# Holding back the issue of weight loads so that at most 3 MB are on their way

## What was changed

Ahead of issuing unit n, SyncE also waits until an earlier unit has landed. Which one is worked out when the program is built: going back from n, the units that together with it make no more than 3 MB (`UNDER_WAY`, in float32 words for one partition) may be under way, and the one before them must have landed. For units of 1 MB it is unit n - 3. Order, places and sizes of the units are as before. The activations and other inputs aren't counted.

```diff
+UNDER_WAY = 3 * W2
+
+
+def landed_before():
+
+
+    out = []
+    for n in range(len(UNITS)):
+        words, k = 0, n
+        while k >= 0 and words + UNITS[k][2] <= UNDER_WAY:
+            words += UNITS[k][2]
+            k -= 1
+        out.append(k)
+    return out
+
+
+LANDED_BEFORE = landed_before()
...
                 elif at >= SLOTS:
 
                     sp.wait_ge(x_lo, KT // 2)
+                if LANDED_BEFORE[n] >= 0:
+
+                    sp.wait_ge(*unit_ready(*UNITS[LANDED_BEFORE[n]][:2]))
                 src = weights[UNIT_AT[n]:UNIT_AT[n + 1]].rearrange("(p w) -> p w", p=P)
                 sp.dma_start(place(n), src).then_inc(w_in[at], 16)
```

## The program it belongs to

```python
def reference(x, mem, w_in, ...):
    # x (1, 512, 1024), mem (1, 256, 1024), D_FF = 2816
    mix = hybrid_mixer(x, w_in, ...)         # z = x @ w_in (1024 x 8192); three branches, gates
    x = layer_norm(ALPHA * x + mix, ...)
    xa = memory_cross_attention(x, mem, w_q, w_k, w_v, w_o)
    x = layer_norm(ALPHA * x + xa, ...)
    ff = (jax.nn.silu(x @ w_gate) * (x @ w_up)) @ w_down
    x = layer_norm(ALPHA * x + ff, ...)
    return x

def hybrid_mixer(x, ...):
    z = x @ w_in + b_in
    z_pool, z_lru, z_b, z_c, z_h, z_gate = jnp.split(z, SPLIT_POINTS, axis=-1)
    y_pool = multiscale_pool(z_pool, pool_w, pool_scale)
    y_lru = rg_lru(z_lru, ...) @ lru_w_out   # a recurrence over all tokens
    y_conv = gated_short_conv(z_b, z_c, z_h, sconv_w, sconv_w_out)
    gates = jax.nn.sigmoid(z_gate).reshape(bsz, s, N_BRANCH, D_MODEL)
    merged = gates[:, :, 0] * y_pool + gates[:, :, 1] * y_lru + gates[:, :, 2] * y_conv
    return merged @ w_mix_out
```

## The kernel as it stood

| | before |
|---|---|
| median of 2 runs | 329.8 us (329.77 to 329.83) |
| the profiled execution's own time | 328.1 us |
| its span, slowest core (all: 325.7 to 326.6) | 326.6 us |
| mean granted TensorE clock, cores 0 to 3 / cores 4 to 7 | 0.984 / 0.899 |
| TensorE busy | 305.5 us (94%) |
| VectorE, ScalarE, GpSimd busy | 121.8, 111.6, 22.0 us |
| DMA queue of SyncE | 101.4 MB, 92.9% of 16 engines' span |
| SyncE's waits for free slots, in total | 164 us |

### Its profile

One profiled execution on the slowest core, in us unless ns is written; L12 is line 12 of the kernel. 1 busy time (PEld: TensorE's weight loads), 2 busy tenths in 40 slices (PEclk: granted clock), 3 DMA queues, 4 the chain that ended last, 5 costly groups with the idle time before them and its releaser, 6 DMA issues.

```text
span 326.6 us, 4005 instructions; the slowest of 8 cores (325.7 to 326.6 us)
## 1 busy us (share of the span) xinstructions
PE 305.5 (94%) x1370; PEld 145.9 (45%) x1370; DVE 121.8 (37%) x209; ACT 111.6 (34%) x160; POOL 22.0 (7%) x23
## 2 busy tenths in 40 slices
PE   1789999999999999999999999999999999999892
PEld 1446443526266646343434348676343333443231
DVE  2668648667546558768212122110040000000003
ACT  3520556884857373697102122201130100120000
POOL 0079800000000000000000000000000000000000
PEclk9899999999999999999998888888857888888886
DMA  6999999999999999999999999999999999999931
GB/s 159 305 334 330 337 335 335 334 331 329 331 329 337 337 325 342 336 338 330 335 333 344 331 336 336 339 343 326 345 337 331 339 341 323 334 334 347 326 131 32
DMA packets 16531, 103.52 MB, mean 317 GB/s; under 512 B 1888, under 2 KB 2400, under 8 KB 5760
## 3 DMA queue, kind: packets, MB, share of 16 engines
q1 hardware_dynamic: 15856, 101.40, 92.9%
q0 software_dynamic: 288, 1.57, 1.4%
q10 hardware_dynamic: 368, 0.30, 0.4%
HBM read 103.00 MB, written 0.26 MB: 316 GB/s over the span
## 4 chain that ended last, share of the span: by engine, by line
PE 74%; DMA 14%; ACT 4%; DVE 3%; issue 2%; SPq 1%; DVEq 0%; ACTq 0%
PE ps L443 35%; DMA ring<-weights 14%; PE ps L548 12%; PE ps L457 5%; PE ps L560 5%; PE ps L690 3%; PE ps L721 3%; PE ps L705 3%; PE ps L469 2%; PE ps L488 2%; PE ps L531 2%; PE ps L475 1%; DVE stats L1190 1%; DVE w_l L999 1%; SPq L371 1%
## 5 line engine op out<-in xcount | busy, mean ns | idle before, releaser
L443 PE MATMUL ps<-ring,x_t 128*64 128x512 f32 (+1 forms) x192 | 48.3, 670 | 0.7 <-DVE x_t L1214 0.7
L443 PE MATMUL ps<-ring,x_near 128*64 128x512 f32 x176 | 41.5, 601 | 0.0
L443 PEld LDWEIGHTS ps<-ring,x_t 128*64 128x64 f32 x192 | 16.9, 160 | 29.9 <-issue 29.9
L443 PEld LDWEIGHTS ps<-ring,x_near 128*64 128x64 f32 x176 | 11.2, 136 | 26.2 <-issue 26.2
L1073 DVE SCALAR_TENSOR_TENSOR v<-zl,par,v 128x512 f32<-128x512 f32 x24 | 20.8, 866 | 3.1 <-ACT v L826 1.5
L548 PE MATMUL ps<-x_h,w_h 128*128 128x512 f32 x64 | 17.9, 414 | 2.9 <-DVE x_l L1050 2.0
L1258 DVE TENSOR_TENSOR hid<-ps,silu 128x512 f32<-128x512 f32 (+1 forms) x3 | 1.9, 647 | 47.1 <-PE ps L443 47.1
L1190 DVE BATCH_NORM_STATS2 stats<-ps 128x6 f32<-128x512 f32 x3 | 2.1, 700 | 44.6 <-PE ps L775 27.2
L785 ACT ACTIVATE w_h<-ring 128x1024 fp32r<-128x1024 f32 x8 | 8.5, 1058 | 29.6 <-DMA ring<-weights 17.0
L548 PE MATMUL ps<-x_l,w_h 128*128 128x512 f32 x64 | 17.4, 407 | 0.0
L548 PE MATMUL ps<-x_h,w_l 128*128 128x512 f32 x64 | 17.3, 406 | 0.0
(11 more groups left out here) (209 smaller groups left out, 409.2 us busy)
## 6 DMA issues: line engine op xcount, KB each, us to landing
ring<-weights SPq DMA_DIRECT2D x69, 1024.0 KB, 27.7
late_ring<-weights SPq DMA_DIRECT2D x12, 1024.0 KB, 26.2
ring<-weights SPq DMA_DIRECT2D x8, 768.0 KB, 22.3
ring<-weights SPq DMA_DIRECT2D x9, 512.0 KB, 28.8
early_ring<-weights SPq DMA_DIRECT2D x2, 1024.0 KB, 30.0
x_raw<-x_window SPq DMA_DIRECT2D x4, 416.0 KB, 10.4
mem<-mem_rows POOLq DMA_DIRECT2D x1, 1024.0 KB, 11.8
rate<-rate_w SPq DMA_DIRECT2D x1, 512.0 KB, 16.4
```

The costliest lines, as they stand in the source:

```text
L443: ins = nc.tensor.matmul(ps[half * T:(half + 1) * T, bank, 0:w], stationary(2 * u + k2), src[:, at:at + w], start=start and k2 == 0, stop= ...
```

## Expected

The prediction took the weight stream as the bound: about 312 us to its end plus 14 us for products and last norm; the sum of 329.8 us plus about 1 us for engines taking turns gave 330.8 us, range 327 to 338 us.

## Measured

Change in run time: +1.4%.

| | before | with the change |
|---|---|---|
| median | 329.8 us (328.6 to 330.9, 10 runs) | 333.9 us (332.7 to 337.5, 11 runs) |
| ratio, 95% interval | | 1.0139, 1.0105 to 1.0173 |
| span, slowest core (all cores) | 326.6 us (325.7 to 326.6) | 332.6 us (326.7 to 332.6) |
| mean span of the 8 cores | 326.1 us | 329.4 us |
| DMA queue of SyncE | 101.4 MB, 92.9% | 101.4 MB, 93.7% |

The change costs 1.4%, 4.1 us. The cap does what it says: a unit now lands 9.5 us after its issue, where 27.7 us were shown in the earlier trace rows. These are the same lines of the page of the kernel with the change (queue, and DMA issues with KB each and us to landing).

The account below looks back on a forecast made before the run.

Parts of the forecast that it names:

- the side: Whole kernel: slightly slower, 330.8 us against 329.8 us; chance 0.75 of staying within 2%, 0.20 of slower by over 2%.
- What bounds the kernel: From 20 us to 300 us: the stream of weights sets the time, DMA share 0.99 to 1.00 at 331 to 337 GB/s.
- Its picture of the end: End of the weight stream: 101.4 MB at 335 GB/s take 303 us, with a start of 5 to 8 us about 312 us.
- The tail behind the last landing: After the weight stream's end: products and the last norm add 14 us.
- That TensorE's speed doesn't set the end: End of the kernel: both dies end together despite mean clocks of 0.98 and 0.90, so TensorE's speed doesn't set it.
- That SyncE's new waits lie off the path: SyncE's issuing: it no longer blocks in a full queue, which lies off the path; waits for free slots don't grow.
- That 2 MB stay queued behind each landing: At each landing that releases an issue: 2 MB still queued, 6.0 us of transfer against 2.8 us of latency, margin 3 us.
- The term for engines that take turns: Along the weight stream: about 1 us added because DMA engines take turns at being the slowest.
- fast engines to idle now and then: DMA engines at landings: some microseconds apart, so fast ones may idle; the slowest, which sets the end, keeps its 2 MB.

## Review

### Why the prediction was right about the side and short on the size

**What bounds the kernel: right where the kernel before took 329.8 us.** The prediction named the stream of weights. There, with the change, the last weights land at 320.8 us on the mean core instead of 317.3, and the mean span grows from 326.1 to 329.4 us with them. Its picture of the end was loose, though: it took 312 us for the end of the stream, but on the slowest core of before the last four units, 2 MB, landed after that, the last of them at 317.3 us. The tail behind the last landing is about 9 us on the mean core, not 14, and didn't change. That TensorE's speed doesn't set the end held for these executions, in which the two dies ended together. It didn't hold where the kernel before took 325.3 us: there the cores of the kernel before with a clock of 0.90 had a mean span of 323.4 us and those with about 0.98 one of 321.5 us, and in traces taken there (with a cap of 6 MB, and with at least 2 MB kept) the chain of the slowest core was TensorE's for 84%.

**That SyncE's new waits lie off the path: right.** SyncE waits 260 us for landings, but with the cap at 6 MB, the same instruction in the same place, the ratio to the kernel before was 0.9996 (0.9970 to 1.0023), and with the same waits under a rule that keeps at least 2 MB queued it was 0.9994 (0.9972 to 1.0015).

**That 2 MB stay queued behind each landing: wrong, and this is the main cause of the loss.** The prediction read the rule for rows of 1 MB units. Eight units of the first part are 512 KB. A unit of 1 MB may go only if it and those under way make no more than 3 MB; with one 512 KB unit among them the rule fits only 2.5 MB, and 1.5 MB stay behind the landing. This holds for 13 of the first 37 units. At 335 GB/s 1.5 MB are 4.7 us of transfer, and 2 MB are 6.3 us (the prediction put 6.0). The rates fell where those units are: by 3.5% from 20 to 120 us, by 1.1% after. Where the change cost 0.46% (0.25 to 0.66), capping only the first part cost 0.67% (0.44 to 0.91), only the second part 0.02% (-0.19 to 0.22), and rounding the rule the other way, so that at least 2 MB stay queued, -0.06% (-0.28 to 0.15). It was shown only there. Where the change cost 1.4% the same cause is inferred from the place of the loss, and over a third of the missing bytes, 0.67 of 1.83 MB, is in the second part, where nearly all units had their 2 MB; what took those is open.

**The term for engines that take turns: too small.** The prediction gave 1 us; the loss was 4.1 us, with 5.5 us lost in the stream and 2.0 us given back at its end, on the mean core. In the profiled execution the slowest core's span rose more than the mean one, because the cores no longer end within 0.9 us of each other but within 5.9 us. The gain at the end is real and was not in the sum: engines held together finish together. Of the bytes that were left at 300 us, the last came 3.5 us later than at 335 GB/s before, and 1.5 us later with the change.

**How it is lost: not as forecast.** The prediction expected fast engines to idle now and then. Under a cap of 2 MB they do: 29.3 us without a packet for the mean engine, and the kernel took 13% longer. Under 3 MB that time is 3.7 us, as before (3.9). The 8 KB packets took 410 ns instead of 394 in the first part. Why a packet takes longer when the queue behind it is short stays open. Plain arithmetic doesn't explain it for the mean landing: from the landing that is waited for to the first packet of the next issue the traces show about 1.1 us, from the last packet to its landing about 0.35 us, and the engines are 2 us apart on average. That makes 3.5 us, against 4.7 us of transfer in 1.5 MB; only where the engines are over 3 us apart (the widest was 4.6 us) would the first of them run dry. A wait for work could be counted into a packet's duration: those over 1.2 us doubled in the first part, from 0.47% to 0.97% of the packets, and carry 6 of the added 16 ns. More contention between engines that are closer together isn't excluded, but with 2 MB kept behind a landing the spread was 2.9 us, near the 2.1 us of the change beside it, and the packets were at 389 ns. Nor does the trace put the loss at the 13 issues alone. In the 5 us around them the change, measured beside, moved 320 GB/s, and around the other issues of the first part 333; with 2 MB kept it was 332 and 341 around the same units.

**What stays open on the size.** The change cost 1.4% where the kernel before took 329.8 us, and 0.46% where it took 325.3 us. A part of the difference may be that in the second case TensorE ended last on the cores with a clock of 0.90, whose mean span grew by 0.5 us (323.4 to 323.9 us). But the cores with a clock of about 0.98, where the stream ended last, lost only 0.9 us there too (321.5 to 322.4 us), against 3.3 us of the mean span in the first case. Where memory gives the stream less, a queue that is too short may cost more; that is a guess, and two points don't show it.

### What to carry to other kernels

A stream held back by "at most X on their way" is limited by what is left when a landing is seen, not by X: work that out unit by unit, since a unit of another size makes a rule on bytes round down. Write the rule the other way, as the least that must stay queued; here 2 MB, 6.3 us at 335 GB/s, was enough and 1.5 MB was not, with engines 2 to 3 us apart. Look at more than the slowest core: where another engine ends last on it, it doesn't show what the stream lost. And a DMA share of 1.00 doesn't say that the stream is whole: compare GB/s of the same stretch.

### What the runs showed of the hardware that had not been expected

- The 16 engines of one queue drift apart when nothing holds them: the spread of one unit's landings grew from 3.6 us at 20 to 40 us to 7.0 us at 280 to 300 us. The rate doesn't fall with it (332 GB/s from 20 to 120 us, 336 from 120 to 300 us) until the end of the stream, where the last weights land 3.5 us later than at the full rate.
- The cost of a short queue has a steep edge. At caps of 6, 3 and 2 MB the ratios were 0.9996, 1.0046 to 1.0139, and 1.133.
- A long queue holds up the engine that issues. In the kernel before, over all cores, no issue of a unit on SyncE took more than 1.2 us while less than 6 MB were on their way; with 8 MB or more on their way 84% of them did take over 1 us, the longest 8.4 us (8.2 us on the slowest core). With the cap at 3 MB the longest took 0.9 us.
- From the start of an issue on SyncE to the first packet of it, with nothing queued ahead, the trace shows 1.0 us (issue of the parameters at 1.07 us, first packet at 2.08 us), 0.6 us after the issue instruction ended. From the last packet of a unit to its last landing it shows about 0.35 us. The Trainium skill, "DMA: Bandwidth & Descriptors", section "Specifications", gives about 0.6 us to the first byte for DMAs issued from SyncE. Counted from the end of the issue instruction the trace agrees, with 0.6 us; counted from its start it is 1.0 us.
